# Layer 0's first conditioning vectors summed in blocks of columns, and token rows fetched by indirect DMA

## The diff under test

Layer 0, first two segments of `w_ada`: they are loaded as four blocks of 256 columns by all 1024 rows. Of the eight row groups of a block PE multiplies three by `cond` (`block_rows`), DVE five (`block_sum`); PE adds DVE's sums in the same bank (`block_columns`). A block is read, its part of the tokens scaled and split, and its products with the first two input tiles made (`first_group`) as soon as it is there. The order of loads and slots at the start is new, and the small transfers are issued by SP rather than ACT.

Experts: the normalized rows of layer 1 are stored to HBM. For expert e+1 PE finds the token numbers (`find_tokens`: `sel` times the numbers), DVE copies them as integers, POOL fetches 128 rows by an indirect DMA, and PE transposes them (`turn_rows`). Expert 0 keeps `gather`.

```diff
+            block = [[("ada", 0, n, b) for n in range(2)] for b in range(KD // 2)]
+            s = block[0] + [("in", 0, 0)] + block[1] + block[2][:1] + [("in", 0, 1)] + block[2][1:] + block[3]
...
+    FIRST_SLOTS = [0, 1, 2, 3, 4, 5, 0, 1, 3, 4, 1, 5, 2]
...
+                if kind == "ada" and j < 2:
+                    d = columns(s, w_ada[0], D * j + 256 * key[3], 256)
...
+            def block_sum(n, b):
+                key = ("ada", 0, n, b)
+                wait_loaded(dve, key)
+                o = acc[:, n, 256 * b:256 * (b + 1)]
+                w = ring[:, slot(key), :].rearrange("p (k n) -> p k n", k=KD)
+                for k in range(BY_TENSOR, KD):
+                    if k == BY_TENSOR:
+                        last = dve.tensor_scalar(o, w[:, k, :], cond[:, k:k + 1], None, ALU.mult)
+                    else:
+                        last = dve.scalar_tensor_tensor(out=o, in0=w[:, k, :], scalar=cond[:, k:k + 1], in1=o, op0=ALU.mult, op1=ALU.add)
...
+            def block_rows(b):
+                for n in range(2):
...
+                    for m in range(2):
+                        for k in range(BY_TENSOR):
+                            last = mm(o[:, 2 * n + m:2 * n + m + 1], w[:, k, m * P:(m + 1) * P], cond[:, k:k + 1], (n, m, k) == (0, 0, 0), False,
+                                      skip_group_check=True)
...
                 if l == 0:
-                    ada_seg(0, 0)
-                    ada_seg(0, 1)
-                for j in range(NIN):
+                    block_columns(0)
+                    for b in range(4):
+                        if b < 3:
+                            block_rows(b + 1)
+                            block_columns(b + 1)
+                        first_group(b)
+                for j in range(2 if l == 0 else 0, NIN):
...
+                    for b in range(4):
+                        if b > 1:
+                            high_part(SPLITS[b - 1])
...
+                        modulated("xT", 0, 0, b)
+                        modulated_high("xT", 0, b)
...
                     reduce_angles()
-                    seg_sum(0, 0, 0)
...
+                    for b in range(1, 4):
+                        block_sum(0, b)
+                        block_read(b - 1)
+                        block_sum(1, b)
+                        block_low(b - 1)
...
-                    if key[0] == "in" and key[2] == 1:
-                        pool.wait_ge(hT_low, 8 * key[1] + 4)
+                    if key == ("in", 1, 1):
+                        pool.wait_ge(hT_low, 12)
...
+                    for t in range(TT):
+                        pool.wait_ge(xn_done, TT * 3 + t + 1)
+                        pool.dma_start(rows_of_x[t * P:(t + 1) * P, :], xn[:, t, :]).then_inc(rows_stored, 16)
+                    pool.wait_ge(rows_stored, 16 * TT)
+                    for e in range(E):
+                        pool.wait_ge(gathered, 2 * e + 2)
+                        pool.wait_ge(index_ready, e + 1)
+                        pool.indirect_dma_start(out=xn[:, 0, :], out_offset=None, in_=rows_of_x[:, :],
+                                                in_offset=bass.IndirectOffsetOnAxis(ap=token_at[:, 0:1], axis=0)).then_inc(rows_loaded, 16)
...
+            def turn_rows(e, b0):
+                pe.wait_ge(rows_loaded, 16 * (e + 1))
+                for k in range(KD):
+                    last = pe.transpose(ps[:, b0 + k // 4, (k % 4) * P:(k % 4 + 1) * P], xn[:, 0, k * P:(k + 1) * P], ident)
...
+            def find_tokens(e, b):
+                pe.wait_ge(sel_ready, e + 2)
+                for t in range(TT):
+                    last = mm(ps[:, b, 0:1], sel[:, t, :].bitcast(F32), const("token")[:, t:t + 1], t == 0, t == TT - 1)
...
                     products("up", ch)
+                    if ch == 0:
+                        pe.wait_ge(free[6], e + MOE_FIRST[6])
+                        find_tokens(e, 6)
...
-                        gather(e + 1, 4)
+                        turn_rows(e, 4)
...
                         dve.wait_ge(xn_high, t + 1)
+                        dve.wait_ge(rows_stored, 16 * TT)
...
                         with dve.If(has_few(dve, e)):
+                            select(e + 1)
                             low_moe(5, e)
-                            select(e + 1)
+                            read_tokens(e, 6)
```

More of the change, by code:

```diff
@@ L60, in shape_constants @@
         "place": np.broadcast_to(np.arange(P, dtype=np.float32)[None, :], (P, P)),
+        "token": (row + P * np.arange(2)[None, :]).astype(np.float32),
         "inv_freq": np.broadcast_to((np.float32(THETA) ** (-np.arange(0, ROPE, 2, dtype=np.float32) / np.float32(ROPE)))[None, :], (P, HALF)).astype(np.float32),
@@ L116, in build_trunk @@
     KH = KD // 2
+    BY_TENSOR = 3
     F_CHUNKS = [(512 * j, min(512, FE - 512 * j)) for j in range((FE + 511) // 512)]
@@ L154, in mixer_slots @@
         else:
-            s = [("ada", 0, n, q) for n in range(2) for q in range(QUARTERS)] + [("in", 0, 0)]
-            for j in range(NIN):
-                if j > 0:
-                    s.append(("in", 0, j))
-                    s += [("ada", 0, n, q) for n, q in ada_beside(j - 1)]
+            block = [[("ada", 0, n, b) for n in range(2)] for b in range(KD // 2)]
+            s = block[0] + [("in", 0, 0)] + block[1] + block[2][:1] + [("in", 0, 1)] + block[2][1:] + block[3]
+            for j in range(2, NIN):
+                s.append(("in", 0, j))
+                for i in [[0], [1, 2]][j - 2] if j < 4 else [j - 1]:
+                    s += [("ada", 0, n, q) for n, q in ada_beside(i)]
             s += [("ada", 0, n, q) for n, q in ada_beside(NIN - 1)]
@@ L187, in build_trunk @@
     WEIGHT_SLOTS, ADA_SLOTS = (0, 1, 2, 3), (4, 5)
+    FIRST_SLOTS = [0, 1, 2, 3, 4, 5, 0, 1, 3, 4, 1, 5, 2]
     SLOT, TURN, PREVIOUS, LANDED, taken, turns = [], [], [], [], [[] for _ in range(NS)], [0] * (2 * NS)
     for n, key in enumerate(LOADS + [("expert", i) for i in range(UNIT)]):
-        if n < 2 * QUARTERS or key[0] == "expert" or key[:2] in (("in", 1), ("br", 1), ("out", 1)):
+        if n < len(FIRST_SLOTS):
+            among = FIRST_SLOTS[n:n + 1]
+        elif key[0] == "expert" or key[:2] in (("in", 1), ("br", 1), ("out", 1)):
             among = range(NS)
@@ L232, in seg_jobs @@
         for i in range(2 if n in GATE_SEGS else 1):
-            job(4 + n if l == 0 and n < 2 else 3 - i, "ada", l, n, i)
+            job(3 - i, "ada", l, n, i)
     def last_seg_jobs(l):
@@ L243, in build_trunk @@
         if l == 0:
-            seg_jobs(0, 0)
-            seg_jobs(0, 1)
+            for b in range(4):
+                job(6 + b % 2, "mod", b)
         for j in range(NIN):
@@ L248, in build_trunk @@
                 for t in range(TT):
-                    job({1: 0, 3: 2, 7: 6}[j] + t, "in", l, j, t)
+                    job({1: 4 if l == 0 else 0, 3: 2, 7: 6}[j] + t, "in", l, j, t)
             if j in TURNED:
@@ L433, in build_trunk @@
         tokens_of = sb("tokens_of", [P, E + 1], I32)
+        token_at = sb("token_at", [P, 1], I32)
+        rows_of_x = nc.dram_tensor("normed_rows", (T, D), F32).ap()
         def const(name):
@@ L455, in build_trunk @@
         mod_ready = sem("modulation_ready")
+        first_mod = sem("first_modulation_blocks")
+        by_tensor = sem("block_rows_summed_by_tensor_engine")
         cond_sig = sem("cond_sigmoid")
@@ L499, in build_trunk @@
         gathered = sem("tokens_gathered")
+        rows_stored = sem("normed_rows_stored")
+        rows_loaded = sem("token_rows_loaded")
+        index_found = sem("token_numbers_in_psum")
+        index_ready = sem("token_numbers_ready")
         xg_ready = sem("gathered_tokens_ready")
@@ L551, in sums_to @@
         def sums_to(l, n, q):
+            if l == 0 and n < 2:
+                return 2 * q + n + 1
             return QUARTERS * (SEGS * l + n) + q + 1
@@ L579, in wait_used @@
                 eng.wait_ge(acc_done, sums_to(l, j, key[3]))
+                if l == 0 and j < 2:
+                    eng.wait_ge(by_tensor, 2 * key[3] + j + 1)
             elif kind == "in":
@@ L723, in _ @@
                 kind, l, j = key[:3]
-                if kind == "ada":
+                if kind == "ada" and j < 2:
+                    d = columns(s, w_ada[0], D * j + 256 * key[3], 256)
+                elif kind == "ada":
                     d = sp.dma_start(place(s, D, 2), quarter_rows(l, j, key[3]))
@@ L748, in _ @@
                 d.then_inc(loaded[s], 16)
-                if key == ("in", 0, 1):
+                if n == NS - 1:
+                    sp.wait_ge(zeroed, 2)
+                    for dst, src in small:
+                        sp.dma_start(dst, src, allow_slow_non_contiguous=True).then_inc(small_loaded, 16)
+                if key == ("in", 0, 2):
                     gain_row(sp, 0, 2)
@@ L885, in half_rows, with block_columns, first_group @@
                 return slice(HEAD * (h % 2), HEAD * (h % 2) + HEAD)
```

(119 more changed lines are left out.)

## The program it belongs to

```python
cond = silu(c)                                   # one vector of 1024
mod = cond @ w_ada[layer] + b_ada[layer]         # w_ada: 2 x 1024 x 6144
sh1, sc1, gt1, sh2, sc2, gt2 = split(mod, 6)
h = rmsnorm(x, norm_gains[layer, 0]) * (1.0 + sc1) + sh1
y = hybrid_mixer(h, ...)                         # begins with h @ w_in, 1024 x 5028
...
# channel sub-layer of layer 1: top 2 of 8 experts for each token
for e in range(8):
    out = out + combine[:, e:e+1] * (silu(xf @ w_gate[e]) * (xf @ w_up[e])) @ w_down[e]
```

## Where the time went without the edit

| | before |
|---|---|
| time, median of 3 (lowest to highest) | 1181.3 us (1181.03 to 1181.64) |
| the profiled execution | 1179.78 us, span 1177.9 us |
| PE busy | 1091.0 us, 93% |
| DVE busy | 812.5 us, 69% |
| ACT busy | 657.2 us, 56% |
| POOL busy | 314.4 us, 27% |
| DMA | 287.81 MB, mean 244 GB/s |

### Profiler output for the unedited kernel

How to read it: one execution, slowest core, us unless ns; L and a number is a source line. 1 busy time by engine, 2 the same in 40 slices (tenths; PEclk the granted TensorE clock), 3 DMA queues, 4 the chain that set the end, 5 groups by cost and what they waited for, 6 DMA issues and landing times.

```text
span 1177.9 us, 17581 instructions
## 1 busy us (share of the span) xinstructions
PE 1091.0 (93%) x6742; PEld 967.8 (82%) x6743; DVE 812.5 (69%) x853; ACT 657.2 (56%) x706; POOL 314.4 (27%) x269
## 2 busy tenths in 40 slices
PE   2598999999999998999999699799999999999996
PEld 2488989879988996798998578799787878788885
DVE  5764886869777866336238577545588898979796
ACT  2435765553333435357664557434578777868773
POOL 1677587711000003985675100000000000000000
PEclk9999998999999998999999679899999999999998
DMA  9986586359887986454345248556589898989892
GB/s 339 355 268 223 189 282 248 108 178 349 289 313 265 334 291 214 156 182 141 114 155 179 72 170 290 196 158 204 202 309 352 291 356 294 346 305 333 317 318 89
DMA packets 138426, 287.81 MB, mean 244 GB/s; under 512 B 10084, under 2 KB 61436, under 8 KB 138108
## 3 DMA queue, kind: packets, MB, share of 16 engines
q1 hardware_dynamic: 128444, 260.43, 63.8%
q0 software_dynamic: 6832, 26.22, 6.3%
q10 hardware_dynamic: 3088, 0.28, 0.2%
HBM read 285.86 MB, written 1.05 MB: 244 GB/s over the span
## 4 chain that ended last, share of the span: by engine, by line
PE 78%; DVE 8%; POOL 5%; ACT 4%; issue 2%; DMA 2%; SPq 0%; DVEq 0%; ACTq 0%; POOLq 0%
PE ps L865 76%; POOL wl L643 4%; DVE acc L1756 3%; ACT wh L1436 1%; DMA ring<-in_w_in 1%; PE ps L1171 1%; DMA ring<-in_w_down_dense 1%; PE ps L923 1%; DVE big L1916 1%; DVE wl L643 1%; DMA bias<-in_b_ada 0%; DVE x L1932 0%; ACT xn L1627 0%; ACT big L1410 0%; POOL rstd L827 0%
## 5 line engine op out<-in xcount | busy, mean ns | idle before, releaser
L1436 ACT ACTIVATE wh<-ring 128x2048 fp32r<-128x2048 f32 (+2 forms) x144 | 262.0, 1826 | 175.9 <-DMA ring<-in_w_up_dense 34.2
L643 POOL TENSOR_TENSOR wl<-ring,wh 128x512 fp32r<-128x512 f32 (+2 forms) x192 | 258.5, 1383 | 137.4 <-ACT wh L1436 130.3
L865 PE MATMUL ps<-hTh,wl 128*128 128x256 f32 x976 | 273.8, 281 | 0.0
L643 DVE TENSOR_TENSOR wl<-ring,wh 128x2048 fp32r<-128x2048 f32 (+1 forms) x96 | 207.0, 2186 | 55.4 <-ACT wh L1436 55.4
L865 PE MATMUL ps<-hTh,wh 128*128 128x256 f32 x760 | 216.1, 284 | 1.8 <-DVE hTl L1736 1.7
L643 DVE TENSOR_TENSOR wl<-ring,whx 128x2048 fp32r<-128x2048 f32 (+2 forms) x90 | 183.1, 2050 | 45.4 <-ACT whx L1436 45.4
L865 PE MATMUL ps<-hTl,wh 128*128 128x256 f32 x760 | 213.6, 281 | 0.0
L1436 ACT ACTIVATE whx<-ring 128x2048 fp32r<-128x2048 f32 (+2 forms) x92 | 158.0, 1726 | 60.2 <-DMA ring<-in_w_gate_dense 27.4
L865 PEld LDWEIGHTS ps<-hTh,wl 128*128 128x128 f32 x976 | 187.1, 192 | 0.0
L825 POOL TENSOR_SCALAR var<-ss 128x1 f32<-128x1 f32 (+1 forms) x17 | 4.6, 269 | 554.0 <-ACT xn L1403 553.8
L865 PEld LDWEIGHTS ps<-hTh,wh 128*128 128x128 f32 x760 | 145.1, 191 | 5.1 <-issue 4.1
(11 more groups left out here) (262 smaller groups left out, 2059.4 us busy)
## 6 DMA issues: line engine op xcount, KB each, us to landing
ring<-in_w_down_moe SPq DMA_DIRECT2D x40, 1024.0 KB, 4.9
ring<-in_w_in SPq DMA_DIRECT2D x36, 1024.0 KB, 6.1
ring<-in_w_gate_moe SPq DMA_DIRECT2D x32, 1024.0 KB, 7.2
ring<-in_w_up_moe SPq DMA_DIRECT2D x32, 1024.0 KB, 6.4
ring<-in_w_ada SPq DMA_DIRECT2D x24, 1024.0 KB, 7.6
ring<-in_w_ada POOLq DMA_DIRECT2D x24, 1024.0 KB, 6.9
ring<-in_w_gate_moe SPq DMA_DIRECT2D x16, 768.0 KB, 4.5
ring<-in_w_up_moe SPq DMA_DIRECT2D x16, 768.0 KB, 4.5
```

The source lines that it names most:

```text
L643: last = eng.tensor_tensor(low_of(key)[:, c], ring[:, slot(key), c], high_of(key)[:, c].bitcast(F32), ALU.subtract)
L865: return pe.matmul(o, a, b, start=start, stop=stop, **kw)
L1436: act.activation(high_of(key), ring[:, slot(key), 0:width(key)], ACT.Copy).then_inc(high, 1)
```

## Forecast, written ahead of the run

The prediction took nearly full PE, with DMA close behind, to bound the expert loop, and DVE's sums, then POOL's low parts, the start. Sum: 1181.3 - 17 - 7 + 2 = 1159 us, range 1150 to 1172.

## Timing with the edit

New time over old: 1.0214, so slower.

The change made the kernel slower. The changed kernel took 1205.86 us (median of 4 runs, 1201.21 to 1211.86) against 1181.16 us (1179.7 to 1181.64) for the kernel before: a ratio of 1.0214, 95% interval 1.0167 to 1.0261. The profiled execution of it took 1201.21 us, with a span of 1196.5 us against 1177.9 us, so the traces account for 18.6 of the 24.7 us between the medians.

What follows compares the result with a forecast made beforehand.

Steps and rivals of the forecast that it cites:

- -17 us for the experts: Expert loop: PE time removed is 20 us in eight experts, taken as 17 because full DMA comes close to PE's need.
- -7 us for the start: Start: input products end at 60 to 64 us instead of 71.9; transfers downstream give some back, so 7 us.
- +2 us for two stores: Before the expert loop: DVE now waits for two stores, charged at 2 us.
- 2.5 us of PE time less in each expert: Expert loop: 3.5 us of gather products become 0.7 us of eight transposes plus about 0.3 us for two one-column products.
- the rate of the DMA (50.3 us): Expert loop: 17.8 MB per expert at a full 354 GB/s takes 50.3 us, against 51.1 us that PE then needs.
- the new instructions cost only their own 0.3 us: Expert loop: the two one-column products that find the token numbers cost PE about 0.3 us per expert.
- the rows arrive in time: Expert loop: over 15 us of products lie between finding token numbers and turning rows, so fetched rows should be there.
- ten tiles land by 39 to 42 us: Start: the landing of ten 1 MB tiles, put at 39 to 42 us, is what limits after the change.
- 60 to 64 us for the end of the products: Start: landing, plus 8 us of sums, scaling and splitting, a block of products and 48 at 0.23 us, instead of 71.9.
- The rival that the prediction named: Rows land late, PE stands 3 us per expert beyond its saving, narrow blocks cancel the start: about 1186 us; slower 0.05.
- later stages give some back: After the start: transfers downstream give back some of the gain from ending at 60 to 64 us, leaving 7 us.

## Afterwards

### Why the prediction was wrong

The prediction was 1159 us in a range of 1150 to 1172, faster with a chance of 0.92. Measured were 1205.86 us. Its sum was -17 us for the experts, -7 us for the start, +2 us for two stores; the traces show +9, +9 and nothing.

**Experts: 2.5 us of PE time less in each expert, so 17 to 20 us in eight.** Two steps failed. The first is a size: eight transposes took 1.0 us and not 0.7, the two products with one column (four records in the trace) 0.6 us and not 0.3, and PE's busy time fell by 1.2 us, from 53.09 to 51.91. The second is the greater one: that PE's time is the loop's time because PE was busy for 53.09 of 53.60 us. That share showed that PE was full, not that the rest could follow a faster PE. With the search for the token numbers and the fetch of the rows left out as well, so that of the gather only eight transposes remained, PE was busy for 51.43 us, an expert took 53.53 us against 53.67 before, and PE stood 1.4 us an expert waiting for the low part of the hidden tokens. The other side is a ring: PE gives back a slot, a tile lands 4.9 us after its issue, ACT and DVE work through their lists in order, and the low part comes out at the end. The prediction saw only one such limit, the rate of the DMA (50.3 us), and not the length of that chain. How long the chain was in the kernel before is not shown: in every kernel with the new expert code DVE also makes `sel`, the 0/1 matrix, ahead of a weight tile's low part, 0.47 us that stand in the chain, and no run put it back. The Trainium skill, "Perfetto Trace Analysis", section "Identifying the Most-Contended Engine", says that a matmul's busy time says little about how close a kernel is to the roofline, since matmuls are pipelined, and that the share of the peak arithmetic and the busy share of the weight loads are better signs. In the kernel before the weight loads were busy for 44.81 of 53.60 us; no run here tests how much room that share leaves.

**Experts: the new instructions cost only their own 0.3 us.** The search for the token numbers was put ahead of the second chunk's gate products, where the 0/1 matrix that DVE makes is not yet done. PE waited 0.8 us there, and all slots behind it came free later. That made an expert 54.5 us. In two kernels without the fetch, at the same PE work, an expert took 54.44 us with the search there and 53.52 us with the search where the gather had been. This place is the main cause of the loop's loss: the 0.9 us are as much as a usual expert of the changed kernel had lost (0.84 us). The loop went from 495.9 to 491.4 us, and in whole runs the ratio to the kernel before fell from 1.0106 to 1.0022.

**Experts: the rows arrive in time.** They did: in one expert of the changed kernel they landed at 1047.4 us and PE began to turn them at 1049.92, and it never waited for them in a usual expert. Whether the fetch costs anything else is open. The loop took 499.3 us with it and 495.9 us without, but a loop with unchanged instructions varied from 490.2 to 493.3 us; a usual expert took 54.55 and 54.44 us.

**Start: ten tiles land by 39 to 42 us, then 60 to 64 us for the end of the products.** PE ended these products at 75.0 us, against 71.9 before. The tenth tile landed at 46.2 us, and from there it took 28.8 us to the end of the products, where the prediction had some 22. Both terms were too small. The mechanisms named (POOL need not wait, products in blocks) did work: the first products begin at 31.1 us instead of 42.7. The landing was mis-sized for a reason that the diff showed and the prediction passed over: 17 small transfers moved from ACT to the one queue that issues the weights. They hold it from 18.57 to 31.14 us, and the DMA falls to 50 GB/s. With these transfers on ACT again the conditioning by blocks took 1189.4 instead of 1195.4 us, the tenth tile landed at 42.6 us, the products ended at 69.4 us, and the first softmax began at 168.4 us instead of 173.5; the kernel before had 164.7. The 26.8 us from the last landing to the end of the products were still more than predicted: PE makes the block products at a granted clock of 0.59 to 0.70, and DVE's sums run into POOL's work. The narrow tiles also move at 333 to 346 GB/s against 399 while the DMA is full. No run tells these apart. The rival that the prediction named, with a chance of 0.05 for a slower kernel, had rows landing late, which didn't happen, and narrow blocks loading slower, which did, with a share that no run separates.

**Start: later stages give some back.** They took more. Behind these products PE waited 5.4 us for the low part of the next input tile, 6.1 us with the small transfers on ACT, where the kernel before had no wait. PE thus went on at 80.4 and 75.5 us instead of 71.7, which is the whole lateness of the first softmax (+8.8 and +3.7 us). The prediction followed the loads only to the tenth tile. This tile was issued at 63.83 and 58.49 us; that it was late because the order of loads is new and DVE's next sums, which give slots back, begin at 59.78 instead of 44.49 us is argued and not shown (54.02 with the small transfers on ACT). At the first expert the changed kernel was 9.7 us late.

**Two stores before the loop: +2 us.** From ACT's copy of the normalized rows to the first expert it took 26.8 us before and 24.7 us after. The stores cost nothing that can be seen.

The main cause of the measured outcome is thus no single one. The two halves cost alone 1.3% (1195.4 us) and 1.5% (1197.2 us), together 2.1%. In the one it is first the hole in the issue of weight tiles, 5 of the 9 us by which the first softmax is late, and then the wait for the tile behind the block products, the other 4. In the other it is the early place of the search, 0.9 us in each usual expert, on top of a loop that made next to no use of PE's saved time. About 6 us of the 25 between the medians show in no trace, as the profiled execution was the fastest of the four.

### What to carry to other kernels

A full engine need not be the only limit: before 2.5 us are taken from it in a loop, follow one buffer around the loop (slot, transfer, each helper in its order) and see how much shorter than the loop that way is. Small transfers have a price at the queue that issues them, here 0.74 us each; they don't belong on the queue that feeds the weights while these are late. When loads are put in a new order, follow them past the last tile that the change is about, as the wait can move to the tile behind it. A new small instruction belongs where its input has long been ready; 1.4 us at the head of a stage shifted every slot behind it and made an expert 0.9 us longer, and the same 0.6 us of work in a later place cost nothing that can be seen.

### What the runs showed of the hardware

- In windows where most bytes came in transfers of 1 MB with rows of 1 KB, the DMA engines were full (share 1.03 to 1.14) and moved 333 to 346 GB/s; where the rows were mostly of 4 KB, 367 to 399 GB/s (share 1.04 to 1.07).
- A sum on 256 columns with two inputs in SBUF took 0.49 us on DVE alone and 1.37 us while POOL read SBUF. The Trainium skill, "SBUF — State Buffer", section "Who interferes with whom", says that a DVE instruction with two SBUF inputs contends with a GpSimd instruction that reads SBUF. The trace agrees: four took 2.05 us alone and 4.70 us where POOL worked beside the first three.
- An indirect DMA of 128 rows of 4 KB kept POOL for 7.15 us and landed 12.2 us after its issue (the first two of the eight kept it for 2.97 and 2.31 us, the others for 7.1 to 7.3). It reads a row for each of 128 places, also for the places that no token fills.

```profile
1035.23 7.15 POOL L890 DMA_INDIRECT xn<-normed_rows,token_at  x1 [47.36 <-DVE token_at L2190]
```

```profile
xn<-normed_rows,token_at POOLq DMA_INDIRECT x1, 12.2
```

- The same instructions take unequal times from trace to trace in the dense stage, which no kernel here changes: from the first `xn<-ps` square to the first `xn<-big` square 210.3 us in the trace of before, and 212.3 to 218.7 us in the seven others. What varies was not looked into. It is why whole runs that differ by some 5 us are compared here by medians, and the steps by the start of the same instruction.
